# Splitting one subtraction between GpSimd and VectorE while a gate matrix is built

### What does this kernel compute?

```python
def peer(h, wq, k1, k2, u, v):          # D_MODEL 2048, 8 heads, 128 keys, top 16
    t = h.reshape(-1, d)
    q = (t @ wq).reshape(T, PEER_HEADS, 2, PEER_KEY_DIM // 2)
    ...                                  # idx: 128 picked experts of each token, g: their gates
    def block(args):
        tb, ib, gb = args
        act = jax.nn.gelu(jnp.einsum('thkd,td->thk', u[ib], tb), approximate=False)
        return jnp.einsum('thk,thkd->td', gb * act, v[ib])
```

### What was edited?

For 11 units of the stretch, POOL subtracts columns 1536 to 2047 of `w_lo` and DVE columns 0 to 1535. POOL starts on its part as soon as ACT has written the high part, waits for its own write, then for DVE's part (a new semaphore `lo_dve`), and counts the unit in `split_done`. DVE no longer counts these units, and waits once, after the stretch, until POOL has counted the last of them. The first unit split in the stretch (k == 1) is left with DVE whole.

```diff
+        lo_dve = sem("lo_dve")
...
+        LO_CUT = 1536
...
+            for n, k in enumerate(range(UNIT0["u1"] + 3, UNIT0["u1"] + LAST_GROUP + 2)):   # POOL
+                eng.wait_ge(hi_done, k + 1)
+                own.do(eng.tensor_tensor(w_lo[k % SPLIT][:, LO_CUT:], raw[:, k % RAW, LO_CUT:],
+                                         w_hi[k % SPLIT][:, LO_CUT:].bitcast(F32), ALU.subtract))
+                eng.wait_ge(lo_dve, n + 1)
+                eng.sem_inc(split_done, 1)
...
+            def lo_left(k):                                                                # DVE
+
+                eng.wait_ge(hi_done, k + 1)
+                eng.tensor_tensor(w_lo[k % SPLIT][:, 0:LO_CUT], raw[:, k % RAW, 0:LO_CUT],
+                                  w_hi[k % SPLIT][:, 0:LO_CUT].bitcast(F32), ALU.subtract).then_inc(lo_dve, 1)
+
             for k in range(1, LAST_GROUP + 1):
                 for n, q in enumerate(GATES_UNIT[k]):
                     if n == min(2, len(GATES_UNIT[k]) - 1):
-                        ahead(UNIT0["u1"] + k - 1)
+                        if k == 1:
+                            ahead(UNIT0["u1"])
+                        else:
+                            lo_left(UNIT0["u1"] + k + 1)
                     picks(q)
...
             gated0(0)
+            eng.wait_ge(split_done, u1 + LAST_GROUP + 2)
             for k in range(LAST_GROUP, 16):
                 ahead(u1 + k)
```

### What does the profiler show before the change?

The page is one execution under the profiler, slowest core; times in us unless marked ns, Lnnn a source line. Parts: engine busy times, 40 slices in busy tenths (PEclk is TensorE's granted clock), DMA queues, the critical chain, the costliest instruction groups (busy, mean ns, idle before and its releaser), DMA issues.

```text
span 3163.4 us, 49697 instructions
## 1 busy us (share of the span) xinstructions
PE 3065.3 (97%) x19428; PEld 2810.0 (89%) x19428; DVE 2239.1 (71%) x3268; ACT 1407.0 (44%) x1670; POOL 142.6 (5%) x168
## 2 busy tenths in 40 slices
PE   7999999999999999999999999999898999999998
PEld 7899889899999999999999999998787888888887
DVE  4766549998867888888888677687655646555564
ACT  4465443366434444444444445434444333333333
POOL 1000000000001101011111000000000000000000
PEclk9999999999999999999999999999999999999999
DMA  5443454456767888888888665544353555555553
GB/s 201 175 145 145 148 194 152 164 209 215 257 239 281 316 298 310 299 315 298 311 299 308 238 240 175 186 164 153 132 177 115 191 191 186 195 186 188 194 189 133
DMA packets 95836, 673.14 MB, mean 213 GB/s; under 512 B 11560, under 2 KB 11584, under 8 KB 15968
## 3 DMA queue, kind: packets, MB, share of 16 engines
q1 hardware_dynamic: 77472, 562.07, 49.2%
q0 software_dynamic: 16224, 94.72, 8.8%
q10 hardware_dynamic: 2016, 14.68, 1.2%
HBM read 652.48 MB, written 18.89 MB: 212 GB/s over the span
## 4 chain that ended last, share of the span: by engine, by line
PE 86%; DVE 10%; ACT 3%; issue 1%; DMA 0%; ACTq 0%; POOL 0%; DVEq 0%; SPq 0%
PE bank L1862 29%; PE bank L1863 15%; PE bank L1890 6%; PE bank L1892 6%; PE bank L1891 6%; PE bank L1840 6%; PE bank L1842 5%; PE bank L1841 5%; DVE w_lo L1085 4%; PE bank L1868 2%; ACT w_hi L653 1%; DVE pick_a L1502 1%; PE bank L1954 1%; PE bank L2154 1%; DVE tmp L1269 1%
## 5 line engine op out<-in xcount | busy, mean ns | idle before, releaser
L1085 DVE TENSOR_TENSOR w_lo<-raw,w_hi 128x2048 fp32r<-128x2048 f32 x532 | 1218.4, 2290 | 543.3 <-ACT w_hi L653 521.0
L1862 PE MATMUL bank<-a_both,w_hi 128*128 128x448 f32 (+1 forms) x3840 | 1259.1, 380 | 7.1 <-DVE a_both L1102 3.9
L1863 PE MATMUL bank<-a_both,w_lo 128*128 128x224 f32 (+1 forms) x4096 | 1060.8, 269 | 0.0
L1862 PEld LDWEIGHTS bank<-a_both,w_hi 128*128 128x128 f32 x3840 | 721.7, 188 | 90.6 <-DVE a_both L1102 4.4
L1863 PEld LDWEIGHTS bank<-a_both,w_lo 128*128 128x128 f32 x4096 | 778.5, 190 | 11.7
L653 ACT ACTIVATE w_hi<-raw 128x2048 fp32r<-128x2048 f32 x308 | 588.4, 1911 | 395.0 <-PE bank L1892 376.9
L1840 PE MATMUL bank<-a_both,w_hi 128*128 128x256 f32 (+1 forms) x1984 | 572.0, 288 | 21.2 <-DVE w_lo L1085 14.0
L666 ACT ACTIVATE w_hi<-raw 128x1536 fp32r<-128x1536 f32 x224 | 333.6, 1489 | 571.4 <-PE bank L1863 570.0
L1841 PE MATMUL bank<-a_both,w_hi 128*128 128x256 f32 (+1 forms) x1984 | 560.1, 282 | 0.0
L1842 PE MATMUL bank<-a_both,w_lo 128*128 128x256 f32 (+1 forms) x1984 | 559.9, 282 | 0.0
L1840 PEld LDWEIGHTS bank<-a_both,w_hi 128*128 128x128 f32 x1984 | 383.8, 193 | 28.8 <-issue 12.3
(11 more groups left out here) (326 smaller groups left out, 2442.0 us busy)
## 6 DMA issues: line engine op xcount, KB each, us to landing
raw<-stream_dram SPq DMA_DIRECT2D x532, 1024.0 KB
gates_scratch<-stage ACTq DMA_DIRECT2D x14, 1024.0 KB, 4.8
gbuf<-gates_scratch POOLq DMA_DIRECT2D x30, 448.0 KB, 7.0
x<-x_dram SPq DMA_DIRECT2D x2, 1024.0 KB, 6.6
x_scratch<-x POOLq DMA_DIRECT2D x1, 2048.0 KB, 11.0
wide<-wide_dram POOLq DMA_DIRECT2D x2, 1024.0 KB, 8.8
mem<-mem_dram POOLq DMA_DIRECT2D x1, 2048.0 KB, 9.5
xm<-x_scratch POOLq DMA_DIRECT2D x1, 2048.0 KB, 9.5
```

The lines of the kernel that those rows point to most:

```text
L1085: eng.tensor_tensor(w_lo[k % SPLIT][:, :], raw[:, k % RAW, :], w_hi[k % SPLIT][:, :].bitcast(F32), ALU.subtract).then_inc(split_done, 1)
L1862: mm(o, hi[:, ks], pair, start=kt == 0, stop=False)
L1863: inst = mm(o2, lo[:, ks], pair[:, 0, :], start=False, stop=False, skip_group_check=True)
```

### How long did it take before?

| what | value |
|---|---|
| time, median of 3 runs | 3161.68 us (3159.88 to 3164.09) |
| the profiled execution's own time | 3165.17 us |
| its span | 3163.4 us |
| granted clock of PE, mean share | 0.991 |
| PE busy | 3065.3 us (97%) |
| DVE busy | 2239.1 us (71%) |
| ACT busy | 1407.0 us (44%) |
| POOL busy | 142.6 us (5%) |
| `w_lo` subtractions on DVE, all 532 units | 1218.4 us, 2290 ns each |
| matmuls of the gate groups, first and last start | 656.4 and 776.0 us |
| chain that ended last, by engine | PE 86%, DVE 10%, ACT 3% |

### What was expected?

DVE was taken to bound the stretch where the gates are built. With POOL's piece free, about 3156 us; with DVE standing 0.9 us a unit, 4 us lost over 11 units. Predicted 3165 us, range 3155 to 3171.

### Faster or slower?

The kernel needs nearly the same time, 0.15% more.

The changed kernel takes 3167.48 us (median of 20 runs, 3164.3 to 3171.7) against 3161.95 us before on the same chips: 1.0015 times as long, with an interval from 1.0008 to 1.0022. It is slower by 5.5 us; the interval allows 2.5 to 7.

What follows compares the result with a forecast made beforehand.

Steps and rivals of the forecast that it cites:

- DVE sets the pace and PE waits about 0.42 us a unit: While the gates are built, DVE takes 10.34 us between low parts; PE waits on it about 0.42 us of each unit.
- the tenth: Further gain per unit from a faster DVE, a tenth, where the four pick_a pace PE's four matmuls.
- 512 columns are worth 0.53 us to DVE, 5.5 to 5.9 us over 11 units: DVE's low-part subtraction loses 512 of 2048 columns: 0.53 us each, 5.9 us over 11 units, capped near 5.5 by PE.
- The signal through POOL is harmless, since PE needs the unit some 5 us later: POOL's signal that a unit is ready comes some 5 us before PE needs it, so the wait itself costs nothing.
- If the two cannot read SBUF together: DVE stands during POOL's subtraction, 0.5 to 1.4 us; at 0.9 us, 11 x 0.37 = 4 us lost; held likelier, at 0.6.
- bounds scaled from a memset: POOL's 512-column subtraction, priced from its 1024-column memset of 0.95 us: at least 0.47 us, perhaps three times that, 1.4 us.
- on the same buffers: POOL starts when ACT's high part is there, just before DVE begins its own low part on those buffers; no separate size.

### Why was the prediction nearly right, and where it was not?

The main cause of the slower kernel: DVE (VectorE) stands still for about 0.98 us each time POOL (GpSimd) runs its 512-column subtraction, and saves only 0.53 us by not doing those columns. With that work on POOL added to the kernel before, on spare data and with no use made of it, the kernel took 3173.05 us against 3163.21 us, and the stretch in which the gates are built grew by 10.8 us, 11 times 0.98. With the new signals kept and only POOL's subtraction left out, it took 3155.98 us and the stretch shrank by 5.7 us.

- **DVE sets the pace and PE waits about 0.42 us a unit.** Right, although the trace named an ACT copy before the waiting matmul. Once DVE was relieved without POOL's work, PE's unit went from 10.34 to 9.83 us with no idle time recorded, 0.51 us less: the 0.42 and the tenth that the prediction gave besides.
- **512 columns are worth 0.53 us to DVE, 5.5 to 5.9 us over 11 units.** Right: the shorter subtraction takes 1.74 us instead of 2.29, and the stretch got 5.7 us shorter where POOL did nothing.
- **The signal through POOL is harmless, since PE needs the unit some 5 us later.** Right: with the signals and no POOL subtraction all 11 units were still counted through POOL and the stretch got shorter, and in the changed kernel PE's recorded waits in the stretch are all for `pick_a`. How long before its use the unit was counted was not measured.
- **If the two cannot read SBUF together, DVE stands for the 0.5 to 1.4 us of POOL's instruction; with 0.9 us, 4 us are lost.** Right in kind, and somewhat low: DVE stood 0.98 us a piece, so the sum is 11 x 0.45 = 4.95 us, which is what the stretch lost. With it the forecast of 3165 us would have been about 3166.6, and the rest up to the measured 3167.48 is inside the interval of the difference, 2.5 to 7 us. That 0.9 came so near is partly luck. It lay between bounds scaled from a memset, while POOL's piece took 1.37 us, almost the upper bound, and DVE stood for only a part of it.
- **DVE would stand where it begins its own part "on the same buffers".** This step failed. What stands is a `pick_a` of the group beside it (in the last unit a `pick_b`), an instruction that has nothing to do with the weight buffers: with POOL working on constants and a spare buffer DVE stood just as long, 0.98 us. Where DVE's part and POOL's began within 0.05 us of each other it was POOL that was held, for 3.54 us instead of 1.37, and DVE still stood afterwards.

The Trainium skill, "SBUF — State Buffer", section "Who interferes with whom", says that a VectorE instruction with two SBUF inputs contends with a GpSimd instruction that reads SBUF but not with one that only writes it, and that `tensor_scalar` can contend as well, in its modes with two ports. The traces agree: POOL's subtraction was held off by the low part (3.54 us) and made `pick_a`, a `tensor_scalar`, stand (0.99 us); a memset of 1024 columns on POOL ran beside the low part with neither longer (0.97 and 2.28 us), but made `pick_a` stand 0.68 us. The section also says that the one that issues first holds the other off for its whole instruction. The recorded starts don't bear that out: POOL's held piece was recorded 0.05 us ahead of the low part (750.34 and 750.39), and a `pick_a` that began 0.17 us before the memset (741.26 and 741.43) took 1.20 us all the same, where 0.34 is usual. So the order of the recorded starts did not tell here who stands. The same skill, "GPSIMD Engine Reference", section "4.1 Engine selection", puts GpSimd at about half VectorE's speed for elementwise work with two inputs. Here 1024 columns took 2.44 us on POOL and 1.21 us on DVE.

So DVE stood for most of a POOL instruction that took about twice as long as the columns were worth to DVE. With half of the columns on POOL it stood 2.07 us to save 1.08 us, and the kernel took 3175.19 us. The runs show that POOL's instruction makes DVE stand, without any signal or shared buffer, and that it matters whether POOL reads or only writes; that the two meet at the access to SBUF is the reading that fits, and no run measured it directly.

### What carries over to other kernels?

Before moving part of an elementwise operation from a busy DVE to an idle POOL, look at what DVE does at the same moment, whichever buffers it uses. Here a `tensor_scalar` of the neighbouring work stood for most of POOL's subtraction, and the split lost about as much (5 us) as it was to win (5.7 us). To find out at small cost, let POOL do the same work on spare data beside the unchanged kernel and see whether an unrelated DVE instruction grows. And take the piece away while its signals stay, as here: that run gives what the idea brings if POOL's work is free, 3155.98 us against 3163.21, before anyone tunes the cut. PE ran at its own pace there, so a larger share on POOL could hardly bring more.

### What did the runs show that was not expected?

- A POOL instruction that only writes is not harmless for DVE: a memset of 1024 columns (0.96 us) made `pick_a` stand 0.68 us, while beside the 2048-column subtraction it cost neither side anything.
- DVE does not stand for all of POOL's instruction: 0.99 us of 1.37 us for 512 columns, 2.07 of 2.44 for 1024, 0.68 of 0.96 for the memset. The other 0.3 to 0.4 us of the recorded span did not hold DVE up. Which part of the instruction that is was not tried.
- POOL, once held off by the low part, mostly did not get in before the `pick_b` that followed either, and took its turn at the next `pick_a` (3.54 us); in the last unit it got in after the low part, and the `pick_b` took 1.75 us. What decides whose turn it is when DVE's instructions follow without a gap stays open.
